# First job of a mixture of experts: rows chosen by products with a hot matrix, ahead of the list of numbers

**Trace summary.** The page is one execution under the profiler, slowest core; times in us unless marked ns, Lnnn a source line. Parts: engine busy times, 40 slices in busy tenths (PEclk is TensorE's granted clock), DMA queues, the critical chain, the costliest instruction groups (busy, mean ns, idle before and its releaser), DMA issues.

```text
span 3418.8 us, 51770 instructions
## 1 busy us (share of the span) xinstructions
PE 3291.5 (96%) x17576; PEld 2589.0 (76%) x17576; DVE 2432.0 (71%) x3724; ACT 1873.3 (55%) x2974; POOL 295.9 (9%) x337
## 2 busy tenths in 40 slices
PE   8999999999999999999988999999999899999997
PEld 6777788887777788887767767888888676678885
DVE  7677577827677577836655458999999547589996
ACT  5566422225566422324553346888888446378886
POOL 0010000000010000000013201111111000011111
PEclk9999999999999999999999999999999999999999
DMA  4211232222211222222210008999999421099996
GB/s 161 80 44 53 84 99 97 95 98 86 87 44 44 93 93 93 94 98 88 86 50 2 14 13 328 359 363 367 358 370 386 180 69 44 38 342 370 389 384 246
DMA packets 162145, 545.96 MB, mean 160 GB/s; under 512 B 28224, under 2 KB 28224, under 8 KB 161984
## 3 DMA queue, kind: packets, MB, share of 16 engines
q1 hardware_dynamic: 141408, 510.14, 41.1%
q0 software_dynamic: 16256, 16.84, 1.5%
q10 hardware_dynamic: 4320, 16.78, 1.3%
HBM read 550.99 MB, written 34.60 MB: 171 GB/s over the span
## 4 chain that ended last, share of the span: by engine, by line
PE 85%; DVE 8%; ACT 4%; issue 2%; DMA 1%; ACTq 0%; DVEq 0%; SPq 0%; POOLq 0%
PE psum L775 23%; PE psum L777 22%; PE psum L776 22%; PE psum L1123 2%; PE psum L1330 1%; PE psum L987 1%; PE psum L955 1%; DVE arena L2413 1%; PE psum L969 1%; PE psum L841 1%; PE psum L815 1%; PE psum L816 1%; PE psum L819 1%; DVE ring_rounded L2240 1%; DVE arena L2443 1%
## 5 line engine op out<-in xcount | busy, mean ns | idle before, releaser
L2964 DVE TENSOR_TENSOR ew_r<-arena,ehigh_r 128x1024 fp32r<-128x1024 f32 x648 | 750.0, 1220 | 18.6 <-ACT ehigh_r L2048 18.2
L2048 ACT ACTIVATE ehigh_r<-arena 128x1024 fp32r<-128x1024 f32 x648 | 631.7, 1052 | 27.5 <-DVE arena L2955 24.3
L1569 ACT ACTIVATE highs<-ring 128x1024 fp32r<-128x1024 f32 x282 | 298.0, 1058 | 628.3 <-PE psum L777 622.0
L2240 DVE TENSOR_TENSOR ring_rounded<-ring,highs 128x1024 fp32r<-128x1024 f32 x282 | 345.4, 1225 | 401.9 <-ACT highs L1569 401.8
L775 PE MATMUL psum<-oab_r,highs 128*128 128x512 f32 x1312 | 532.2, 406 | 5.6 <-DVE fm_r L2469 4.3
L777 PE MATMUL psum<-oab_r,ring_rounded 128*128 128x512 f32 x1328 | 524.9, 395 | 0.0
L776 PE MATMUL psum<-h_r,highs 128*128 128x512 f32 x1184 | 464.7, 393 | 0.0
L775 PE MATMUL psum<-ehigh_r,xT_high_r 128*128 128x512 f32 x832 | 336.6, 405 | 0.0
L777 PE MATMUL psum<-ehigh_r,xT_low_r 128*128 128x512 f32 x832 | 326.1, 392 | 0.0
L776 PE MATMUL psum<-ew_r,xT_high_r 128*128 128x512 f32 x832 | 324.5, 390 | 0.0
L775 PEld LDWEIGHTS psum<-oab_r,highs 128*128 128x128 f32 x1312 | 246.9, 188 | 71.3 <-issue 16.6
(11 more groups left out here) (436 smaller groups left out, 6100.9 us busy)
## 6 DMA issues: line engine op xcount, KB each, us to landing
arena<-in_moe_w SPq DMA_DIRECT2D x648, 512.0 KB, 5.8
ring<-in_wstream SPq DMA_DIRECT2D x312, 512.0 KB, 3.3
arena<-rows_out_m ACTq DMA_DIRECT2D x8, 1024.0 KB, 8.0
rows_in_m<-arena ACTq DMA_DIRECT2D x4, 1024.0 KB, 4.1
arena<-rows_in_m ACTq DMA_DIRECT2D x2, 2048.0 KB, 10.5
x<-in_xT SPq DMA_DIRECT2D x8, 256.0 KB, 6.5
result<-x SPq DMA_DIRECT2D x8, 256.0 KB, 2.9
arena<-rows_in_m,arena POOLq DMA_INDIRECT x58
```

The source lines that it names most:

```text
L1569: act.activation(highs[:, r % HIGHS, :], ring[:, r, :], ACT.Copy) \
L2048: act.activation(ehigh_r[p], ew[:, p, :], ACT.Copy).then_inc(expert_cast[mi], 1)
L2240: dve.tensor_tensor(ring_r[:, c % R, :], ring[:, c % R, :], high.bitcast(F32), ALU.subtract).then_inc(weights_split, seq.step(ch="split"))
L2964: TT(ew_r[p], ew[:, p, :], ehigh_r[p].bitcast(F32), ALU.subtract).then_inc(expert_split[mi], 1)
```

**Starting point.**

| | us |
|---|---|
| median of three executions | 3425.7 (3420.23 to 3427.06) |
| profiled execution, time | 3420.63 |
| profiled execution, span | 3418.8 |
| PE busy | 3291.5 (96%) |
| DVE busy | 2432.0 (71%) |
| ACT busy | 1873.3 (55%) |
| POOL busy | 295.9 (9%) |
| mean granted clock of PE | 0.986 of full speed |

**Reference program.**

```python
def hierarchical_moe(x, w_group, w_expert, w13, w2):
    ...
    group_prob = jax.nn.softmax((xf @ w_group).astype(jnp.float32), axis=-1)
    p_group, group_idx = lax.top_k(group_prob, 1)
    expert_logits = (xf @ w_expert).astype(jnp.float32).reshape(n, N_GROUPS, EXPERTS_PER_GROUP)
    in_group = expert_logits[jnp.arange(n), group_idx[:, 0]]
    top_p, top_i = lax.top_k(jax.nn.softmax(in_group, axis=-1), TOP_K)
    gate = (p_group * top_p / jnp.sum(top_p, axis=-1, keepdims=True)).reshape(m)
    expert_id = (group_idx * EXPERTS_PER_GROUP + top_i).reshape(m)
    ...
    x_rows = xf[row_tok].reshape(n_blocks, MOE_BLOCK, d)

    def expert_block(args):
        xb, e = args
        hcat = xb @ w13[e]
        hid = jax.nn.silu(hcat[:, :EXPERT_FF]) * hcat[:, EXPERT_FF:]
        return hid @ w2[e]

    y_rows = lax.map(expert_block, (x_rows, block_eid)).reshape(n_rows, d)
    y = jax.ops.segment_sum(y_rows * row_gate[:, None], row_tok, num_segments=n)
```

**Modification.** A hot matrix of the first job (first_hot: which token stands at which of its 128 places) is formed as soon as job and place of the choices are known, and 32 products of htm with it give the first job's rows, turned, in two banks of PSUM. The products of the list stand behind them, with three idle products ahead in place of five, and the two runs of idle products behind the list are dropped, as are the gather and the turn of the first job. ScalarE casts the first four slots of weights, and VectorE splits the first two, ahead of the list; the gatherings on GpSimd start with the second job, and the loads of weights no longer wait for the first gather. On VectorE one operation is dropped (the mask by a product with g2), and the sum of the group exponentials and its reciprocal stand further back.

```diff
@@ -446,6 +446,7 @@
         rt = [rt_all[:, NT * i:NT * i + NT] for i in range(6)]
+        group_exp, group_dif = (rt[5][:, 3, 16 * i:16 * i + 16].rearrange("p (t c) -> p t c", c=NG) for i in range(2))
         rc = take(24, NT)
@@ -460,12 +461,14 @@
         hs = take(EFF)
-        hT_high, hT_low = take(4, P), take(4, P)
+        hT_both = take(KD, P)
+        hT_high, hT_low = hT_both[:, 0:4], hT_both[:, 4:8]
+        first_hot = xT_high[:, 0:NT, :]
         ym = take(D)
...
         first_rows = [rounded(n, v) for n, v in (
-            ("first_rows_high", place_hot), ("first_rows_low", ym.rearrange("p (k c) -> p k c", c=P)))]
+            ("first_rows_high", hT_both), ("first_rows_low", ym.rearrange("p (k c) -> p k c", c=P)))]
         xT_high_r, xT_low_r, hT_high_r, hT_low_r = (rounded(n, v) for n, v in (
@@ -560,8 +563,6 @@
                 for k in range(KD):
-                    if k == 4:
-                        sp.wait_ge(rows_gathered[m], 32)
                     load(k, up_rows(first, k))
@@ -698,7 +699,7 @@
                 pool.wait_ge(dve_done, seq.at(f"{m}.tok"))
-                gather_rows(token_of[:, 0:1])
+                gather_rows(token_of[:, 1:2])
                 pool.wait_ge(dve_done, seq.at(f"{m}.idx"))
@@ -715,7 +716,7 @@
                 def gather(job):
-                    number(gidx, token_of, job, gather_number[mi], job)
+                    number(gidx, token_of, job, gather_number[mi], job - 1)
                     gather_rows(gidx)
@@ -727,19 +728,18 @@
-                for job in range(2):
-                    pool.wait_ge(rows_turned[mi], job + 1)
-                    pool.wait_ge(rows_gathered[mi], job * 16 + 32)
-                    gather(job + 1)
+                pool.wait_ge(rows_turned[mi], 2)
+                pool.wait_ge(rows_gathered[mi], 32)
+                gather(2)
                 with pool.Fori(0, last) as i:
                     pool.wait_ge(rows_turned[mi], i + 3)
-                    pool.wait_ge(rows_gathered[mi], i * 16 + 64)
+                    pool.wait_ge(rows_gathered[mi], i * 16 + 48)
                     gather(i + 3)
...
                 scatter(last)
-                pool.wait_ge(rows_gathered[mi], n * 16 + 48)
+                pool.wait_ge(rows_gathered[mi], n * 16 + 32)
                 pool.wait_ge(rows_scattered[mi], n * 16 + 16)
@@ -1311,7 +1311,19 @@
                     .then_inc(pe_done, seq.step(f"{m}.jrow"))
-                idle_products(5, 2)
+                idle_products(3, 2)
+                pe.wait_ge(act_done, seq.at(f"{m}.h7"))
+                pe.wait_ge(dve_done, seq.at(f"{m}.first"))
+                def rows_chosen(b):
+                    for k in range(4):
+                        for t in range(NT):
+                            mm = pe.matmul(psum[:, 6 + b, k * P:(k + 1) * P], htm[:, t, (4 * b + k) * P:(4 * b + k + 1) * P],
+                                           first_hot[:, t, :], start=(t == 0), stop=(t == NT - 1))
+                    return mm
+                rows_chosen(0).then_inc(pe_done, seq.step(f"{m}.first0"))
+                rows_chosen(1).then_inc(rows_turned[int(m[1])], 1)
                 for n in range(2 * NT):
@@ -1352,16 +1364,12 @@
-                idle_products(8, 7)
-                pe.wait_ge(rows_gathered[mi], 32)
-                turn_x()
-                idle_products(2, 7)
                 for k in range(KD):
...
                     if k == 6:
-                        pe.wait_ge(rows_gathered[mi], 48)
+                        pe.wait_ge(rows_gathered[mi], 32)
                         turn_x()
@@ -1372,7 +1380,7 @@
                         if t == 6:
-                            pe.wait_ge(rows_gathered[mi], i * 16 + 64)
+                            pe.wait_ge(rows_gathered[mi], i * 16 + 48)
                             turn_x()
@@ -2023,7 +2031,7 @@
                 act.wait_ge(dve_done, seq.at(f"{m}.ge"))
-                act.activation(rt[1][:, :, 0:NG], rt[0][:, :, 0:NG], ACT.Exp) \
+                act.activation(group_exp, group_dif, ACT.Exp) \
                     .then_inc(act_done, seq.step(f"{m}.gx"))
@@ -2040,7 +2048,6 @@
                 n = last + 1
-                meet(f"{m}.ex")
                 mi = int(m[1])
@@ -2052,11 +2059,13 @@
+                def first_rows_out(b):
+                    if b == 0:
+                        act.wait_ge(pe_done, seq.at(f"{m}.first0"))
+                    else:
+                        act.wait_ge(rows_turned[mi], 1)
+                    act.activation(first_rows[0][:, 4 * b:4 * b + 4].rearrange("p k c -> p (k c)"), psum[:, 6 + b, :],
+                                   ACT.Copy).then_inc(rows_high[mi], 1)
@@ -2073,11 +2082,15 @@
+                for c in range(4):
+                    cast(c, 16)
+                    if c == 2:
+                        first_rows_out(0)
+                first_rows_out(1)
+                meet(f"{m}.ex")
                 act.wait_ge(rows_written[0], seq.at(f"{m}.hd0"))
                 act.wait_ge(rows_written[1], seq.at(f"{m}.hd1"))
-                for c in range(KD + AHEAD):
-                    if c == 4:
-                        first_rows_out()
+                for c in range(4, KD + AHEAD):
                     cast(c, 16)
@@ -2861,25 +2874,19 @@
                     dve.wait_ge(dve_done, seq.so_far())
-                g0, g1, g2, g3 = (rt[i][:, :, 0:NG] for i in range(4))
+                g2, g3 = (rt[i][:, :, 0:NG] for i in (2, 3))
                 reduce(col(0), gl, ALU.max)
-                step(g0, gl, across(col(0), NG), ALU.subtract, op=TT, mark=f"{m}.ge")
+                step(group_dif, gl, across(col(0), NG), ALU.subtract, op=TT, mark=f"{m}.ge")
...
                 step(g3, g2, 1.0, BIG, ALU.subtract, ALU.mult, op=TS)
-                dve.wait_ge(act_done, seq.at(f"{m}.gx"))
-                reduce(col(1), g1, ALU.add)
-                dve.reciprocal(col(2), col(1)).then_inc(dve_done, seq.step())
-                dve.wait_ge(dve_done, seq.so_far())
...
                     return v.rearrange("p t (g e) -> p t g e", e=EPG)
-                for v, op in ((g2, ALU.mult), (g3, ALU.add)):
-                    step(groups(rt[4]), groups(el if op == ALU.mult else rt[4]),
-                         v.unsqueeze(3).to_broadcast([P, NT, NG, EPG]), op, op=TT)
+                step(groups(rt[4]), groups(el), g3.unsqueeze(3).to_broadcast([P, NT, NG, EPG]), ALU.add, op=TT)
                 for c in range(2):
@@ -2933,20 +2940,41 @@
                 dve.wait_ge(dve_done, seq.so_far())
+                nearest = whole[:, 0:NT]
+                step(rk, job, float(2 * T), pos, ALU.mult, ALU.add, op=STT)
+                step(nearest, rk[:, 0:NT], rk[:, NT:2 * NT], ALU.min, op=TT)
+                step(first_hot, rows(cc("places")), across(nearest, P), ALU.is_equal, op=TT, mark=f"{m}.first")
                 step(job_hot, rows(cc("places")[:, 0:JOBS], 2 * NT), across(job, JOBS), ALU.is_equal, op=TT)
...
                          mark=f"{m}.hot{c}")
+                dve.wait_ge(act_done, seq.at(f"{m}.gx"))
+                reduce(col(1), group_exp, ALU.add)
+                dve.reciprocal(col(2), col(1)).then_inc(dve_done, seq.step())
                 dve.wait_ge(act_done, seq.at(f"{m}.e2"))
...
                 step(col(13), col(12), col(9), ALU.mult, op=TT)
+                mi = int(m[1])
+                def split(p, value):
+                    dve.wait_ge(expert_cast[mi], value)
+                    TT(ew_r[p], ew[:, p, :], ehigh_r[p].bitcast(F32), ALU.subtract).then_inc(expert_split[mi], 1)
+                def first_rows_rest(b):
+                    high, low = (v[:, 4 * b:4 * b + 4].rearrange("p k c -> p (k c)") for v in first_rows)
+                    dve.wait_ge(rows_high[mi], b + 1)
+                    TT(low, psum[:, 6 + b, :], high.bitcast(F32), ALU.subtract).then_inc(rows_low[mi], 1)
+                split(0, 1)
+                first_rows_rest(0)
+                split(1, 2)
+                first_rows_rest(1)
                 dve.wait_ge(pe_done, seq.at(f"{m}.numbers"))
                 step(idx, psum[:, 0, 0:JOBS], 0.0, float(1 << 20), ALU.is_equal, ALU.mult, op=TS)
@@ -2957,23 +2985,13 @@
                 meet(f"{m}.ex")
...
+                split(2, 3)
...
                 def gated(job, bank=3):
@@ -2983,9 +3001,7 @@
-                for c in range(KD + AHEAD):
-                    if c == 4:
-                        first_rows_rest()
+                for c in range(3, KD + AHEAD):
                     split(c, c + 1)
...
```

**Predicted.** Routing was taken to bound the kernel where the change acts, VectorE and TensorE passing short steps to each other. Gains of 5 us in the first experts and 4.5 in the second gave 3425.7 - 9.5 = 3416.2 us; predicted 3416, range 3411 to 3422.

**Outcome.** The edit hardly moved the run time (-0.17%).

| | before | changed |
|---|---|---|
| median, us | 3424.31 (20 executions, 3416.95 to 3429.12) | 3418.51 (20 executions, 3412.12 to 3421.98) |
| span of the profiled execution, us | 3418.8 | 3413.2 |
| PE busy, us | 3291.5 | 3281.2 |
| DVE busy, us | 2432.0 | 2431.6 |

The ratio is 0.9983, with a 95% interval from 0.9977 to 0.9990: 5.8 us less, between 3.4 and 7.9. The forecast was 9.5 us less.

What follows compares the result with a forecast made beforehand.

Steps and rivals of the forecast that it cites:

- the band of 0.2%: Whole kernel: the changed time lies within 0.2% of the time before; chance 0.16, against 0.78 faster and 0.06 slower.
- how much earlier the first expert product comes: Start of the expert products: 5 us earlier in the first experts (near 2072), 4.5 us in the second.
- the handover: Between the products of the list and the first expert product: list and handover take 1.4 us, as before.
- The 32 products of 128x128: New products ahead of the first experts: 0.23 us apart, 7.0 to 7.4 us in all at the full clock.
- VectorE reached the places: Ahead of the places in the first experts: VectorE drops about 0.7 us of group sums.
- the idle products did not meet the low clock: Second experts: idle products take 1.4 us each, so the three that remain last until about 2990.2.
- that casts, splits and the later gather fit behind six row blocks of expert products: After the first expert products start: this work, with the second job's gather, should fit there, with little to spare.
- The strongest way to the other side, a clock that stays low through all 32 products: Both experts: TensorE's lower clock makes the products 7 us longer in each place, about 3430 us; no separate chance given.

**Why the prediction was near, and the step that failed.**

**The outcome.** The changed kernel took 3418.5 us against 3424.3, 5.8 less (3.4 to 7.9), where 9.5 less had been forecast: direction and range held, the size did not. The 0.17% lies in the band of 0.2% that had been given a chance of 0.16, though its interval (0.10 to 0.23) reaches past it. The main cause of the gain is that the first job no longer waits for a gather for which the loads of weights are held: counted from the last turn of the logits, its first expert product comes 4.2 us earlier in the first experts and 5.4 in the second. Of that the second job keeps 2.3 and 3.8 us, 6.1 together. The main cause of what is missing is VectorE's order of work behind the list of numbers: the rest of the second job's rows stood behind ten splits, and TensorE waited 1.85 us for it in the first experts.

**Right in the sum: how much earlier the first expert product comes.** The forecast gave 5.0 and 4.5 us for the two places (the first and the second experts); the traces show 4.2 and 5.4. That this makes 9.6 of 9.5 is luck in part, as one error of 0.8 and one of 0.9 cancel. In the first place 0.3 us of the error is a reading: the forecast took the end of the idle products, 2076.93, for the start of the first product, which stands at 2076.67. Another 0.3 is the handover: from the end of the list's products to the first expert product 1.72 us passed, where 1.4 had been put. The 32 products of 128x128 took 7.38 us (7.0 to 7.4 forecast). VectorE reached the places 0.77 us earlier in the first place (0.7 forecast). In the second place the way there was another: the idle products did not meet the low clock (three took 2.84 us, not 4.2), and TensorE stood 1.80 us for the hot matrix instead.

**Wrong: that casts, splits and the later gather fit behind six row blocks of expert products.** The casts and the gather did. The splits did not. The forecast put no sum under this step, and it did not name the one operation that stands behind all splits, the rest of the second job's rows. From the end of the list VectorE needs 1.24 us until it starts, 11.44 for ten splits and 1.21 for the rest, so that 13.8 us pass before the second job can start. TensorE's eight blocks and the turn, begun 0.1 us behind the list, take 12.1. Of the 9.6 us won at the first product, 3.5 were given back there, 1.9 in the first place and 1.6 in the second, where slow first products of TensorE stood beside VectorE's order as a second bound. In the kernel before, four splits were done while TensorE ran idle products; the change took away the time in which they were hidden. Forming the rest two splits earlier, and nothing else, took the stretch from the end of the list to the second job's first product from 14.1 to 12.1 us in the first place. In the times this step is too small to be told (0.19% under the kernel before, 0.10 to 0.28).

The Trainium skill, "TensorE: Matmul & The Clock Gate", section "Architectural detail: the array is 16× 32×32, not 1× 128×128", says that VectorE's queue is a strict first-in, first-out queue. The traces agree: the rest started only when the tenth split ended, though its input had been evicted 2.1 us before.

**The strongest way to the other side, a clock that stays low through all 32 products, did not come.** They stood 0.23 us apart in both places. The clock did fall in the second place, behind them: in the gap of 1.37 us before the first expert products, of which seven then ran at the 1.2 GHz level and lost 1.4 us. That loss alone cost nothing. With two idle products put into the gap the expert products ran fast, and TensorE then waited 1.27 us for VectorE; from the end of the list to the second job it stayed at 13.8 us. Moving the rest ahead of two splits alone left 13.7 there, as the clock fell again. Only with both did it fall, to 12.3.

**What the gain is not.** It is not the removal of idle products that outlast the gather: the kernel before with five of them for eight brought the first product 1.0 and 2.7 us forward and gained nothing in time (ratio 1.0002, 0.9993 to 1.0011), with the second job only 0.6 and 0.8 us earlier. There the second job waited for its last weights, as the loads stood still until the gather had landed. Nor is it the freed loads alone: with five idle products and the wait of the loads for the gather removed too, the gather took 7.1 us beside the loads from its issue until TensorE could turn the rows, and the time was no better (1.0004, 0.9995 to 1.0013). The second job started 2.6 and 2.3 us later there; some 1.8 us of each is TensorE's clock, which fell to 0.50 behind the wait for the gather, and without that it would still have been 0.8 and 0.5 later by these traces (an estimate). With rows that come from products the loads run on and nothing waits for the gather of the first job. The Trainium skill, "Trainium Kernel Development and Optimization", section "Key Constraints", says that transfers issued from SyncE, ScalarE and GpSimd run on the same 16 DMA engines and interleave. The 7.1 us agree with that: with the loads held, the kernel before had its gather issued at 2067.95 and its loads flowing again by about 2072, some 4 us later.

**Open.** How much of the 0.3 us between 6.1 us in the traces and 5.8 in the times is real can't be told; executions of one kernel spread over 10 to 12 us, each reading of a trace is of one execution, and stretches that the change does not touch differ by up to 1.5 us between the two traces. Why the clock fell at another point of the second place in different executions (in the idle products ahead of the hot matrix, or behind the list) is not explained. In both executions with the gap filled it had already fallen in those idle products (5.49 us for three, against 2.84), so it is not shown either that the filling is what kept it up behind the list.

**What to carry to other kernels.**

When work is pulled ahead on one engine, follow the other engines in their own order up to the next point where they meet, and add up every operation ahead of that point, not only the one that each product needs. Idle products or a wait can be the time in which another engine works off its queue; removing them moves the bound there. Winning back the time that a low clock costs gains nothing while another engine binds at the same point: here each of two bounds, taken away alone, left the second place where it was.

**What was not expected of the hardware.**

- A gather of 128 rows of 4 KB beside running loads (390 GB/s) took 7.1 us from its issue to the turn that waits for it, and 6.2 us to its landing in the changed kernel, against some 4 us with the loads held; 5 had been expected.
- Behind the list VectorE stood 1.0 to 1.24 us before its first split, with no other engine to wait for in the profile; the program reads the number of jobs into a register there, and the engines meet. Which of the two takes the time is not shown.
- The granted clock fell to 0.50 at the end of the gap of 1.37 us in the second place, with TensorE idle for 1.80 us once more 9 us before it; in the first place a gap of 1.72 us left it at 1.00, there with the clock at 0.50 during the idle products some 10 to 13 us before it.
